# A woven attention chain moved from the ticks that fetch U rows to those that fetch V rows

**Profiler page.** One profiled execution on the slowest core, in us unless ns is written; L12 is line 12 of the kernel. 1 busy time (PEld: TensorE's weight loads), 2 busy tenths in 40 slices (PEclk: granted clock), 3 DMA queues, 4 the chain that ended last, 5 costly groups with the idle time before them and its releaser, 6 DMA issues. The chain is left out here.

```text
span 3243.2 us, 34457 instructions
## 1 busy us (share of the span) xinstructions
PE 2151.4 (66%) x12021; PEld 1480.2 (46%) x12021; DVE 1758.2 (54%) x3064; ACT 818.7 (25%) x1218; POOL 1161.9 (36%) x1070
## 2 busy tenths in 40 slices
PE   7999600556127562376300559996899899978998
PEld 4638200112012121222000119985799799767996
DVE  2355799706870657925588005546555455544553
ACT  3433100001110001210000004442444454434443
POOL 1000177776685675865777760001000000010000
PEclk9989855788558876688655889998999999989999
DMA  7674699999999999899999984541155445421553
GB/s 273 206 281 151 261 400 409 379 409 394 365 320 409 408 396 392 306 384 408 379 366 375 409 353 162 187 144 54 59 176 187 146 162 183 158 95 59 176 186 107
DMA packets 239725, 865.34 MB, mean 267 GB/s; under 512 B 28236, under 2 KB 28764, under 8 KB 239352
## 3 DMA queue, kind: packets, MB, share of 16 engines
q0 software_dynamic: 147456, 536.94, 42.9%
q1 hardware_dynamic: 87264, 316.71, 28.2%
q10 hardware_dynamic: 4888, 10.23, 0.9%
HBM read 862.70 MB, written 1.05 MB: 266 GB/s over the span
## 5 line engine op out<-in xcount | busy, mean ns | idle before, releaser
L1943 DVE CUSTOM_DVE_ANT_0 sb_arena<-sb_arena,sb_h 128x1024 f32<-128x1024 f32 x512 | 617.5, 1225 | 280.5 <-DMA sb_arena<-in_peer_u,sb_arena 268.7
L657 POOL DMA_INDIRECT sb_arena<-in_peer_u,sb_arena x512 | 594.3, 1161 | 328.9 <-issue 144.8
L562 DVE TENSOR_TENSOR sb_w_lo<-sb_w,sb_w_hi 128x1024 fp32r<-128x1024 f32 (+1 forms) x377 | 454.0, 1218 | 382.4 <-ACT sb_w_hi L550 377.1
L657 POOL DMA_INDIRECT sb_arena<-in_peer_v,sb_arena x512 | 499.5, 976 | 234.7 <-issue 143.8
L562 POOL TENSOR_TENSOR sb_w_lo<-sb_w,sb_w_hi 128x1024 fp32r<-128x1024 f32 (+1 forms) x17 | 44.1, 2593 | 1380.3 <-ACT sb_w_hi L550 1380.3
L942 PE MATMUL ps<-sb_arena 128*32 128x512 f32 x2048 | 340.5, 798 | 279.1 <-DMA sb_arena<-in_peer_v,sb_arena 272.8
L550 ACT ACTIVATE sb_w_hi<-sb_w 128x1024 fp32r<-128x1024 f32 (+1 forms) x394 | 407.7, 1049 | 366.5 <-DMA sb_w<-in_ffn 248.8
L1145 PE MATMUL ps<-sb_xT_hi,sb_w_hi 128*128 128x256 f32 x1408 | 399.9, 284 | 0.0
L1145 PE MATMUL ps<-sb_xT_hi,sb_w_lo 128*128 128x256 f32 x1408 | 398.6, 283 | 0.0
L1145 PE MATMUL ps<-sb_xT_lo,sb_w_hi 128*128 128x256 f32 x1408 | 398.6, 283 | 0.0
L942 PEld LDWEIGHTS ps<-sb_arena 128*32 128x32 f32 x2048 | 74.1, 131 | 527.8 <-issue 525.5
(11 more groups left out here) (340 smaller groups left out, 2933.3 us busy)
## 6 DMA issues: line engine op xcount, KB each, us to landing
sb_w<-in_ffn SPq DMA_DIRECT2D x264, 512.0 KB, 3.7
sb_w<-in_ada_w SPq DMA_DIRECT2D x112, 512.0 KB, 5.8
sb_w<-in_peer_w_q SPq DMA_DIRECT2D x48, 512.0 KB, 7.6
sb_w<-in_kv_w SPq DMA_DIRECT2D x32, 512.0 KB, 9.4
sb_w<-in_fox_w_in SPq DMA_DIRECT2D x24, 512.0 KB, 3.3
sb_w<-in_ma_w_vo SPq DMA_DIRECT2D x16, 512.0 KB, 3.6
sb_arena<-in_peer_u,sb_arena POOLq DMA_INDIRECT x512, 6.6
sb_arena<-in_peer_v,sb_arena POOLq DMA_INDIRECT x512, 7.1
```

The costliest lines, as they stand in the source:

```text
L562: e.tensor_tensor(WL[:, pos % RING, 0:n], W[:, pos % RING, 0:n], WH[:, pos % RING, 0:n].bitcast(F32), ALU.subtract).then_inc(lo_ready, 1)
L657: pool.indirect_dma_start(ROW[:, r % ROWS, :], None, d[("peer_v" if kind else "peer_u") + str(layer)], bass.IndirectOffsetOnAxis(ap=(LISTE ...
L1943: v.tensor_tensor_reduce(out=x, in0=x, in1=H[:, t, :], scale=1.0, scalar=0.0, op0=ALU.mult, op1=ALU.add, accum_out=DOTS[:, t, n:n + 1]).th ...
```

**Old kernel.**

| | us |
|---|---|
| median of 3 runs | 3242.56 |
| lowest to highest | 3233.07 to 3248.82 |
| the profiled execution | 3244.97 |
| its span | 3243.2 |
| VectorE busy | 1758.2 (54%) |
| GpSimd busy | 1161.9 (36%) |
| VectorE's reductions of U rows, 512 | 617.5 (1225 ns each) |
| GpSimd's issues of U rows, 512 | 594.3 (1161 ns each) |
| GpSimd's issues of V rows, 512 | 499.5 (976 ns each) |

**Task.**

```python
def peer_ffn(h, w_q, sub_keys, peer_u, peer_v):
    ...
        s_top, i_top = lax.top_k(s, PEER_TOPK)
        ...
        g = jax.nn.softmax(g_top, axis=-1)
        u = jnp.take(peer_u, expert, axis=0)
        act = jax.nn.gelu(jnp.einsum('thkd,td->thk', u, xb).astype(jnp.float32), approximate=False)
        vv = jnp.take(peer_v, expert, axis=0)
        return jnp.einsum('thk,thkd->td', (g * act).astype(xb.dtype), vv)

def stick_breaking_mixer(h, k, v, w_q, q_norm_g, w_out):
    ...
        z = jnp.einsum('bhtd,bhsd->bhts', q[:, :, t0:end], k[:, :, :end]).astype(jnp.float32)
        strict = jnp.arange(end)[None, :] < (t0 + jnp.arange(SB_BLOCK))[:, None]
        log1m = jnp.where(strict, -jax.nn.softplus(z), 0.0)
        between = lax.cumsum(log1m, axis=3, reverse=True) - log1m
        a = jnp.where(strict, jnp.exp(jax.nn.log_sigmoid(z) + between), 0.0)
        outs.append(jnp.einsum('bhts,bhsd->bhtd', a, v[:, :, :end].astype(jnp.float32)))
    ...
```

**Modification.** Only the list of ticks differs. Steps 0 to 13 (mixing in, norms, keys, values, queries, their scaling and turning) keep their ticks. Step 14 (first scores) moves from tick 17 to 30, the four groups of attention from ticks 18 to 31 to ticks 31 to 41, the turning of the values and the output projection from 33 to 35 to 43 to 45, the norm and the queries for the experts from 36 to 44 to 46 to 53, the sub keys from 45 to 54, the two picks from 46 and 47 to 55 and 56.

```diff
-        PACE = [0, 1, 2, 3, 4, 6, 7, 9, 10, 12, 13, 14, 15, 16, 17, 18, 20, 22, 24, 26, 28, 30, 31, 33, 34, 35, 36, 37,
-                38, 40, 41, 43, 44, 45, 46, 47]
+        PACE = [0, 1, 2, 3, 4, 6, 7, 9, 10, 12, 13, 14, 15, 16, 30, 31, 33, 34, 36, 37, 39, 40, 41, 43, 44, 45, 46, 47,
+                48, 49, 51, 52, 53, 54, 55, 56]
```

**Forecast.** Gathering of U and V rows was taken to set the end. Per chain, 19 us won beside U, less 5 to 8 beside V and 7 to 9 for late picks: about 5 net, 10 in all, giving 3232 us (3205 to 3262).

**Outcome.** Change in run time: +0.71%.

| | before | after |
|---|---|---|
| median of 14 runs each, us | 3249.26 | 3272.87 |
| ratio, after to before | | 1.0071 (95% interval 1.0049 to 1.0093) |
| span of the profiled execution, us | 3243.2 | 3271.1 |

A forecast was written before the change was run, and what follows sets the result against it.

The forecast's parts named there:

- The lateness: V windows: picks start nine ticks (48 us) later and end some 17 us behind the window's end, instead of 31 ahead.
- The first step that failed: Start of the next U window: twelve rows of buffer (16 us) hide part of the late picks, leaving 7 to 9 us lost.
- The second step that failed: U windows with a chain: without attention about 62 rows gain 0.3 us each, some 19 us per chain, 38 in all.
- The third: V windows: attention slowing GpSimd as it did beside U would lose 5 to 8 us per chain.
- The strongest way to be slower: V windows: 24 us attention groups delay TensorE's gathering matmuls, some 27 us lost per chain; 3265 us with late picks; slower 0.22.

**Why the prediction was wrong.**

The main cause: moving attention into the V ticks pushed the sub keys, and with them the two picks on VectorE, behind the end of the V window, and the next U window can't begin before VectorE has finished them. (In a U window GpSimd fetches rows that VectorE reduces, up to the GELU; in a V window it fetches rows that TensorE adds up, up to VectorE's next reduction.) The two V windows grew by 18.0 and 24.1 us, the U windows with a chain shrank by 6.6 and 6.8; with the late picks alone and attention left where it was, the V windows grew by 16.1 and 20.6 us, and with attention moved but all behind it pressed together, so that the picks came five ticks earlier than in the change, by 3.3 and 3.4.

- **The lateness was forecast, the price was not.** The prediction had the picks 48 us later and 17 us behind the end of the V window, and the first V window shows that: VectorE began the next U window 16.6 us behind the last V matmul. From the copying of the first sub key scores to that first reduction it took 63.2 to 63.5 us in each V window where the picks came last, so such a window lasts as long as it takes to the sub keys plus 63.2: 151.4 + 63.2 = 214.6 after the change. Before, 102.1 + 63.2 = 165.3 was 31 us less than the 196.6 the rows took. That slack was 31 us and the move 49 us. In the second V window the slack was 31 us too and the move 55.
- **The first step that failed: twelve rows of buffer would hide half of this, so that 7 to 9 us are lost per chain, 14 to 18 in all.** With the late picks alone the kernel took 30 us more (19 to 40). In its trace the two U windows behind a V window, which begin with twelve rows in hand, took 222.6 + 191.0 = 413.6 us, against 230.8 + 183.3 = 414.1 before: of 16.1 + 20.6 = 36.7 us of lateness 0.5 came back. By the 36th row these windows were 6.5 and 3.2 us ahead of before; but GpSimd, its buffers full, had stood still for 10.6 and 13.0 us, VectorE still had 92 rows to reduce as they came, and in the second window these took 141.5 us against 130.6. That window holds the same work in all five kernels and took 169.3 to 191.0 us, so the 0.5 is no better known than that; that the loss was more than 14 to 18 us, the timed interval shows as well.
- **The second step that failed, and by as much: 0.3 us a row for 62 rows, 19 us won per U window.** The U windows won 6.6 and 6.8. The forecast took GpSimd's 1.71 us for an issue with attention against 1.41 without. After the change GpSimd took 1.52 and 1.54 us (100.5 us for 66 issues, 103.0 for 67); and the stretch that gave 1.41 had 31 us of a V window in it, without which it gives 1.44 (183.3 us for 127). What ends the window is reductions: in the first U window the last 64 before the GELU took 98.9 us before and 90.8 after, 8 us less. The wait from the last reduction to the GELU grew from 4.4 to 6.3 us, since the change left the first scores and half a group at ticks 30 and 31. With these behind the GELU too, the first U window took 215.6 us, 12.0 less than before, and the second 206.8, 24.0 less; but the kernel was no faster, since the sub keys came another 9.8 and 13.2 us later. The second window's gains are not attention's alone: with the late picks alone, attention left in place, it was 8.2 us shorter, having begun with twelve rows in hand.
- **The third: attention beside the V rows costs 5 to 8 us per chain.** It cost less. The last V matmul ended 197.9 us behind the GELU, against 197.4 before (200.5 against 197.9 in the second V window), at a DMA share of 0.98 beside attention. The sub keys, at the same tick, came 1.9 and 3.5 us later than with the late picks alone. With attention beside V and the rest pressed together by five ticks, the V windows took 199.9 and 198.8 us, and the kernel 0.9965 of the time before (0.9935 to 0.9996).
- **The strongest way to be slower** was forecast as slow groups holding up the matmuls, and the time given for it, 3265 us, was near the measured 3272.9; its mechanism was not the one, and the nearness is luck. A group took 19.6 us from one exponential to the next beside V, 4 us less than beside U, and the rows' matmuls were 0.6 and 2.6 us late.

The sum as it came out in the traces: -6.6 + 18.0 - 6.8 + 24.1 - 4.8 = +23.9 us, where -10 was forecast (from 3242.56, the median of the three runs known then). The last term, a U window without a chain, is not shown to come from the change: windows with that same work took 169.3 to 191.0 us in five kernels.

**What to carry to other kernels.**

When a step of a chain is moved, follow the chain to the work that the next stage waits for, and compare the end of that with the end of the stage: here 31 us of slack met a move of 49. Don't count on a buffer of loaded rows to hide a late start of the engine that must work through all of them: in the trace with the late picks alone, 0.5 of 36.7 us came back. And a rate read from an issuing engine is not that of the consumer: count what ends the window, there, and in a stretch that holds no other stage.

**What the runs showed of the hardware.**

GpSimd's issue of a row took 0.93 to 0.95 us beside an idle VectorE (303 issues in the trace of the kernel before, from 699 to 1930 us) and up to 1.99 us while VectorE reduces, very unevenly: of the 96 issues there of more than 1.5 us, 91 overlapped a reduction and the other five another instruction of VectorE, but 202 of the 352 that overlapped a reduction took 1.05 us or less. In the U window without a chain, in a kernel where it ran fast and one where it ran slowly (attention beside V with the rest pressed together, then the late sub keys alone):

```profile
1584.40:1753.70 169.30, 2.87 (x13) 0.41 (x5) 159.55 (x259) 0.00 (x0) 130.29 (x129) 0.50 1.01 396
```

```profile
1613.30:1804.30 191.00, 0.35 (x1) 0.06 (x1) 158.63 (x259) 0.01 (x1) 152.44 (x121) 0.50 0.91 323
```

The same 128 reductions keep VectorE busy for 159 us, but GpSimd's issues take 1.01 us on average in the one (130.29 / 129) and 1.26 in the other (152.44 / 121), and the DMA share is 1.01 or 0.91. The Trainium skill's page "GPSIMD Engine Reference", section "Key points", says that GpSimd shares its SBUF interfaces with VectorE and contends with instructions that have two inputs in SBUF; the reduction is one (a row and the tokens), and the rise from 0.94 to 1.99 us beside it agrees. What decides how often the two collide in a window stays open.
